# Two product tiles in one PSUM bank, and one matmul in each group cut in two

**Profile.** How to read it: one execution, slowest core, us unless ns; L and a number is a source line. 1 busy time by engine, 2 the same in 40 slices (tenths; PEclk the granted TensorE clock), 3 DMA queues, 4 the chain that set the end, 5 groups by cost and what they waited for, 6 DMA issues and landing times.

```text
span 2857.8 us, 57612 instructions
## 1 busy us (share of the span) xinstructions
PE 2683.5 (94%) x25522; PEld 2540.8 (89%) x25522; DVE 1842.0 (64%) x2396; ACT 1330.4 (47%) x1800; POOL 178.4 (6%) x167
## 2 busy tenths in 40 slices
PE   6999996888889999999999989999989999999997
PEld 1489995767778999999999989999989999999997
DVE  3787655766666767666866666557666556566655
ACT  1244434455345654355345555456555443343443
POOL 0121001111001000000000020000020000000001
PEclk9999997999989999999999999999999999999999
DMA  9766652222265466755766545442445555655552
GB/s 366 287 228 231 237 184 69 88 79 86 93 229 192 145 188 208 270 177 186 266 207 194 178 151 169 150 163 88 148 148 189 191 182 189 197 192 193 180 200 90
DMA packets 289274, 514.94 MB, mean 180 GB/s; under 512 B 10096, under 2 KB 122736, under 8 KB 288896
## 3 DMA queue, kind: packets, MB, share of 16 engines
q1 hardware_dynamic: 286016, 500.21, 52.4%
q0 software_dynamic: 2576, 7.96, 0.9%
q10 hardware_dynamic: 432, 3.07, 0.3%
HBM read 508.98 MB, written 2.10 MB: 179 GB/s over the span
## 4 chain that ended last, share of the span: by engine, by line
PE 80%; DVE 8%; ACT 6%; issue 3%; DMA 3%; POOL 0%; DVEq 0%; ACTq 0%; SPq 0%
PE ps L820 45%; PE ps L828 22%; ACT WHb L1269 2%; PE ps L722 2%; DMA RAWa<-in_ada_w 1%; PE ps L952 1%; PE ps L789 1%; DVE WLb L1803 1%; DMA RAWb<-in_ffn_w_out 1%; PE ps L752 1%; DVE ACCs L1786 1%; PE ps L968 1%; PE ps L1124 1%; PE ps L928 0%; PE ps L1032 0%
## 5 line engine op out<-in xcount | busy, mean ns | idle before, releaser
L820 PE MATMUL ps<-XB,WHb 128*128 128x256 f32 x4608 | 654.1, 284 | 29.4 <-issue 10.5
L820 PEld LDWEIGHTS ps<-XB,WHb 128*128 128x128 f32 x4608 | 589.6, 191 | 39.4 <-issue 18.5
L1803 DVE TENSOR_TENSOR WLb<-RAWb,WHb 128x2048 fp32r<-128x2048 f32 (+1 forms) x196 | 426.4, 2191 | 247.4 <-ACT WHb L1269 247.3
L1269 ACT ACTIVATE WHb<-RAWb 128x2048 fp32r<-128x2048 f32 (+1 forms) x196 | 357.7, 1837 | 313.6 <-PE ps L828 254.0
L1803 DVE TENSOR_TENSOR WLd<-RAWd,WHd 128x2048 fp32r<-128x2048 f32 x144 | 328.3, 2290 | 256.8 <-ACT WHd L1269 256.8
L1269 ACT ACTIVATE WHd<-RAWd 128x2048 fp32r<-128x2048 f32 x144 | 274.5, 1917 | 335.1 <-PE ps L828 335.1
L828 PE MATMUL ps<-XB,WLb 128*128 128x256 f32 x2304 | 366.9, 281 | 0.0
L820 PE MATMUL ps<-XD,WHd 128*128 128x256 f32 x2560 | 352.1, 280 | 9.0 <-issue 6.1
L820 PEld LDWEIGHTS ps<-XD,WHd 128*128 128x128 f32 x2560 | 320.4, 189 | 11.5 <-issue 7.1
L828 PEld LDWEIGHTS ps<-XB,WLb 128*128 128x128 f32 x2304 | 312.9, 190 | 0.0
L820 PE MATMUL ps<-FB,WHd 128*128 128x256 f32 x2048 | 277.2, 277 | 1.1 <-DVE R L1859 0.8
(11 more groups left out here) (331 smaller groups left out, 3468.7 us busy)
## 6 DMA issues: line engine op xcount, KB each, us to landing
RAWb<-in_ffn_w_in SPq DMA_DIRECT2D x168, 512.0 KB, 5.1
RAWd<-in_w_up SPq DMA_DIRECT2D x64, 1024.0 KB, 5.5
RAWd<-in_w_down SPq DMA_DIRECT2D x64, 1024.0 KB, 5.1
RAWa<-in_ada_w SPq DMA_DIRECT2D x48, 1024.0 KB, 7.1
RAWa<-in_rwkv_w_rkv SPq DMA_DIRECT2D x48, 1024.0 KB, 5.5
RAWb<-in_ffn_w_out SPq DMA_DIRECT2D x36, 1024.0 KB, 5.5
RAWs<-in_ada_w SPq DMA_DIRECT2D x24, 1024.0 KB, 5.0
RAWb<-in_ada_w SPq DMA_DIRECT2D x24, 1024.0 KB, 6.6
```

Source lines behind the costliest of these rows:

```text
L820: pe.matmul(banks[tile_bank[i]][:, z:z + T], WH[tag][:, w, o:o + P], acts(k)[:, z:z + T], start=(k == 0 and half == 0), stop=False, skip_g ...
L1269: act.activation(WH[tag][:, n % WN, 0:size], RAW[tag][:, slot_of[i], 0:size], ACT.Copy).then_inc(s_wh, 1)
L1803: dve.tensor_tensor(WL[tag][:, n % WN, 0:size], RAW[tag][:, slot, 0:size], WH[tag][:, n % WN, 0:size].bitcast(F32), ALU.subtract).then_inc ...
```

**Timings so far.**

| | us |
|---|---|
| median of 3 executions (2847.15 to 2854.38) | 2854.36 |
| span of the profiled execution | 2857.8 |
| TensorE matmuls busy (25,522) | 2683.5 (94%) |
| TensorE weight loads busy | 2540.8 (89%) |
| VectorE busy | 1842.0 (64%) |
| ScalarE busy | 1330.4 (47%) |
| TensorE's share of the chain that ended last | 80% |

**Computes.**

```python
# first block: RWKV-7 mixing, then an FFN with a causal convolution over 3 tokens
r, k, v = jnp.einsum("nbtd,nde->nbte", x_rkv, w_rkv)            # three 2048 x 2048 products
...
x = x + g_m * _rms(y @ w_o, norm_mix_post)
gate, val = jnp.split(_causal_dwconv(h @ w_in, conv_w, conv_b), 2, axis=-1)   # 2048 x 11008
f = (jax.nn.silu(gate) * val) @ w_out                           # 5504 x 2048
x = x + g_f * _rms(f, norm_ffn_post)
# second block: window attention beside HGRN-2, then an FFN with squared relu
proj = jnp.einsum("bsd,de->bse", rmsnorm(x, mix_pre_gain), w_in)              # 2048 x 5376
...
x = x + rmsnorm(mixed @ w_out, mix_post_gain)
u = jax.nn.relu(rmsnorm(x, mlp_pre_gain) @ w_up)                # 2048 x 8192
x = x + rmsnorm((u * u) @ w_down, mlp_post_gain)                # 8192 x 2048
```

**Patch.** The three products of a tile all go to the same 256 columns, and the tiles of a group share banks in pairs: tile 0 and 1 in the first bank, 2 and 3 in the next. Only the first matmul into a bank has `start`. A bank is freed by one semaphore that the product's reader raises (`read_out`), and evacuations work on 512 columns, two tiles at a time: one ScalarE copy, or one VectorE operation, without the add of two halves. In `p` and in the second FFN VectorE reads PSUM itself and multiplies by the row norm; in the first FFN ScalarE reads PSUM twice. In the last chunk of a group the two tiles of a pair alternate. In ten products, in the third chunk of each group, the first matmul is issued as two, of `cut` and 256 - `cut` columns.

```diff
+        gemms = [g_r, g_k, g_v, g_o] + [x for p in g_f for x in p] + [g_p, g_o2] + [x for p in g_m for x in p]
+        for gm in gemms:
...
+            for i in range(gm.tile0, gm.tile_end, 2):
+                b = next(b for b in by_age if b < {g_p: 6, g_r: 5}.get(gm, 7))
+                by_age.remove(b)
+                by_age.append(b)
+                tile_bank += [b, b]
+                tile_before += [in_bank.get(b), None]
+                in_bank[b] = gm.read_out(i + 2 - gm.tile0)
...
+            cut_at = {g_r: 128, g_k: 192, g_v: 64, g_f[0][0]: 128, g_f[1][0]: 64, g_f[2][0]: 192, g_m[0][0]: 128,
+                      g_m[1][0]: 32, g_m[2][0]: 224, g_m[3][0]: 160}
+
             def gemm(gm, acts, ready, limit, stage=None, hook=None):
...
                         def high(kk_, k, t, half):
                             i = gm.base[g] + t
-                            if half == 0 and k == 0 and tile_before[i] is not None:
-                                pe.wait_ge(s_ev, tile_before[i] + 1)
-                            o, z = kk_ * width + t * P, half * T
-                            pe.matmul(banks[tile_bank[i]][:, z:z + T], WH[tag][:, w, o:o + P],
-                                      acts(k)[:, z:z + T], start=(k == 0 and half == 0), stop=False,
-                                      skip_group_check=True)
+                            first = half == 0 and k == 0 and t % 2 == 0
+                            if first and tile_before[i] is not None:
+                                pe.wait_ge(*tile_before[i])
+                            o, z, x = kk_ * width + t * P, t % 2 * T, half * T
+                            cut = cut_at.get(gm, T) if (ci, kk_, t, half) == (2, 0, 0, 0) else T
+                            pe.matmul(banks[tile_bank[i]][:, z:z + cut], WH[tag][:, w, o:o + P],
+                                      acts(k)[:, x:x + cut], start=first, stop=False, skip_group_check=True)
+                            if cut < T:
+                                pe.matmul(banks[tile_bank[i]][:, z + cut:z + T], WH[tag][:, w, o:o + P],
+                                          acts(k)[:, x + cut:x + T], start=first, stop=False, skip_group_check=True)
 
                         def low(kk_, k, t):
                             i = gm.base[g] + t
-                            o = kk_ * width + t * P
+                            o, z = kk_ * width + t * P, t % 2 * T
                             last = k == chunks[-1]["ks"][-1]
-                            mm = pe.matmul(banks[tile_bank[i]][:, 0:T], WL[tag][:, w, o:o + P], acts(k)[:, 0:T],
+                            mm = pe.matmul(banks[tile_bank[i]][:, z:z + T], WL[tag][:, w, o:o + P], acts(k)[:, 0:T],
                                            start=False, stop=last, skip_group_check=True)
...
                         if g and ch is chunks[-1]:
-                            for t in range(nt):
+                            for t0 in range(0, nt, 2):
                                 for half in range(2):
                                     for kk_, k in enumerate(ch["ks"]):
-                                        high(kk_, k, t, half)
+                                        for t in range(t0, t0 + 2):
+                                            high(kk_, k, t, half)
                                 for kk_, k in enumerate(ch["ks"]):
-                                    mm = low(kk_, k, t)
+                                    for t in range(t0, t0 + 2):
+                                        mm = low(kk_, k, t)
...
             def evac_to(dst, stage=None):
                 def evac(gm, g):
-                    for t in range(n_tiles(gm, g)):
-                        i = gm.base[g] + t
-                        act.wait_ge(s_tile, i + 1)
-                        act.activation(dst(gm, g, t), banks[tile_bank[i]][:, 0:T], ACT.Copy).then_inc(s_evh, 1)
...
+                    for t in range(0, n_tiles(gm, g), 2):
+                        act.wait_ge(s_tile, gm.base[g] + t + 2)
+                        act.activation(dst(gm, g, t), b2(bank_of(gm, g, t)), ACT.Copy).then_inc(s_ev, 2)
...
             def accumulate(gm, g, first, end):
-                for t in range(first, end):
-                    i, d = gm.base[g] + t, to_r(gm, g, t)
-                    dve.wait_ge(s_tile, i + 1)
-                    dve.tensor_tensor(d, banks[tile_bank[i]][:, 0:T], d, ALU.add).then_inc(s_acc, 1)
-                    dve.wait_ge(s_acc, tally.up("acc"))
-                    dve.tensor_tensor(d, banks[tile_bank[i]][:, T:2 * T], d, ALU.add).then_inc(s_ev, 1)
+                for t in range(first, end, 2):
+                    d = to_r(gm, g, t)
+                    dve.wait_ge(s_tile, gm.base[g] + t + 2)
+                    dve.tensor_tensor(d, b2(bank_of(gm, g, t)), d, ALU.add).then_inc(s_acc, 2)
```

More of the change, by code:

```diff
@@ L97, in __init__, with read_out @@
         self.tile_end = i
+        self.sem, self.at = None, 0
+    def read_out(self, tiles):
+        return self.sem, self.at + tiles
 def two_blocks(nc, A):
@@ L225, in two_blocks @@
         s_wh, s_wl, s_used, s_tile = sem("wh"), sem("wl"), sem("used"), sem("tile")
-        s_evh, s_acc, s_ev = sem("evh"), sem("acc"), sem("ev")
+        s_ev, s_acc = sem("ev"), sem("acc")
         s_adp, s_row, s_rowc = sem("adp"), sem("row"), sem("rowc")
@@ L270, in two_blocks @@
         hV = Steps(sem("hV"), "ss mx nm dn rc".split())
+        tile_bank, tile_before, in_bank = [], [], {}
+        by_age, done = [], Tally()
+        for gm in gemms:
+            if gm in (g_r, g_o, g_f[0][0], g_o2):
+                by_age = list(range(7))
+            if gm is g_p:
+                by_age, bank6_read = [2, 3, 4, 5, 0, 1], in_bank[6]
+                gm.sem, name = s_ps, "ps"
+            elif gm in [f1 for f1, _ in g_f]:
+                gm.sem, name = s_cv, "cv"
+            elif gm in [f1 for f1, _ in g_m]:
+                gm.sem, name = s_um, "um"
+            elif gm in [f2 for _, f2 in g_f + g_m]:
+                gm.sem, name = s_acc, "acc"
+            else:
+                gm.sem, name = s_ev, "ev"
+            n = gm.tile_end - gm.tile0
+            gm.at = done.up(name, n) - n
+            for i in range(gm.tile0, gm.tile_end, 2):
[5 more added lines that the diff above has]
+                in_bank[b] = gm.read_out(i + 2 - gm.tile0)
         def ada_half_no(number, k):
@@ L283, in two_blocks @@
         chunk_done, n_used = {}, 0
-        for gm in [g_r, g_k, g_v, g_o] + [x for p in g_f for x in p] + [g_p, g_o2] + [x for p in g_m for x in p]:
+        for gm in gemms:
             for g, chunks in enumerate(gm.groups):
@@ L448, in fb, with bank_of, two @@
             return FB[:, k, :]
+        def bank_of(gm, g, t):
+            return banks[tile_bank[gm.base[g] + t]]
+        def two(gm, g, t):
+            j = gm.base[g] - gm.tile0 + t
+            return slice(j, j + 2)
         def to_r(gm, g, t):
-            return R[:, gm.base[g] - gm.tile0 + t, :]
+            return R[:, two(gm, g, t), :]
         def to_k(gm, g, t):
-            return K[:, gm.base[g] - gm.tile0 + t, :]
+            return K[:, two(gm, g, t), :]
         def to_v(gm, g, t):
-            return HV[:, gm.base[g] - gm.tile0 + t, 1:T + 1]
-        def to_pj(gm, g, t):
-            return PJ[:, p_slots[p_groups[g][t]], :]
+            return HV[:, two(gm, g, t), 1:T + 1]
         def n_tiles(gm, g):
@@ L609, in g_read @@
             if name == "p":
-                return s_ev, g_p.tile_end
+                return g_p.read_out(NP_)
             on_act = name.startswith(("it", "L5", "L6"))
@@ L615, in g_before @@
             u = G_USES.index(name) - 3
-            return g_read(G_USES[u]) if u >= 0 else (s_ev, g_p.tile0 + 40)
+            return g_read(G_USES[u]) if u >= 0 else g_p.read_out(40)
         bkv = BK[:, :, :].rearrange("p (g c) (s n) -> p g (c s) n", c=2, s=2)
@@ L644, in two_blocks @@
         first_banks = [tile_bank[g_o2.tile0 + t] for t in range(4)]
-        o_banks = [banks[b][:, :] for b in range(7) if b not in first_banks]
+        o_banks = [banks[b][:, :] for b in range(7) if b not in first_banks][:3]
         b_banks = o_banks + [banks[7][:, :]]
@@ L835, in gemm @@
                         if g and ch is chunks[-1]:
-                            for t in range(nt):
+                            for t0 in range(0, nt, 2):
                                 for half in range(2):
                                     for kk_, k in enumerate(ch["ks"]):
-                                        high(kk_, k, t, half)
+                                        for t in range(t0, t0 + 2):
+                                            high(kk_, k, t, half)
                                 for kk_, k in enumerate(ch["ks"]):
-                                    mm = low(kk_, k, t)
-                                if hook and t == nt // 2 - 1 and full:
+                                    for t in range(t0, t0 + 2):
+                                        mm = low(kk_, k, t)
```

(136 more changed lines are left out.)

2 lines of the change are left out of this document (removed).

**Outcome.** The kernel now needs 1.4% less time.

The changed kernel took 2809.83 us (median of 4, 2806.01 to 2815.12) against 2850.76 us (median of 4, 2846.77 to 2854.38) for the kernel before: 41 us less, a ratio of 0.9855 with a 95% interval of 0.9835 to 0.9876. The span of the profiled execution fell from 2857.8 to 2804.2 us, by 53.6 us; 31 more executions of the kernel before lay between 2838.83 and 2859.79 us, so its profiled execution was one of the longer ones.

What follows compares the result with a forecast made beforehand. The prediction took TensorE to bound the kernel nearly everywhere the change acts. Waits 15, product ends 2 and rate 20, less 3 for the cuts, made 34 us saved: 2820 us, range 2785 to 2846.

Steps and rivals of the forecast that it cites:

- both causes: In the large products: fewer TensorE waits on PSUM banks, and matmuls moved from the slower issue rate to the faster.
- both gains: Removed waits, 15 us plus 2 us at product ends, and 20 us from matmuls moved to the faster rate.
- TensorE bounds: Nearly everywhere the change acts, TensorE bounds; large products issue at two rates, 116.3 against 111.7 ns a matmul.
- The cut turns the rate: RWKV products and first FFN's up products: a cut in every group moves them to the fast rate, saving 20 us.
- a possible 30 for the rate: RWKV products and first FFN's up products: 6,432 matmuls at 4.6 ns each if all ran fast; two thirds taken.
- a shifted phase of weight loads against matmuls: How a cut in every group would move products to the fast rate; a guess that no row showed.
- The waits: TensorE's bank waits in R, PJ and UT: 15 us of 16.6 us would go, plus 2 us at product ends.
- listed bank waits: Bank waits ended by an evacuating add: 7.7 and 1.4 us (R), 5.4 us (PJ), 2.1 us (UT).
- Twice as many tiles before a bank must be read: PSUM banks: two tiles to a bank let twice as many stand unread; each tile also loses a 415 ns add.
- The cuts' price: 50 cuts in RWKV and both FFNs' products: put at 3 us lost, since two halves replace one whole.
- the upper bound of 6 us: Most that the 50 cuts could cost, from 115 ns for each matmul of 128 columns.
- The other side: Last 600 us and more fall to the slow rate, about 23 us lost, giving 2863 us; chance of slower 0.08.

**Why the prediction was right, and what it mis-sized.**

The forecast was 2820 us, 34 us faster, in a range of 2785 to 2846; the kernel took 2809.83, 41 us faster. Direction, place and both causes were right. That the total came within some 10 us is in part luck: both gains were put too low and the price of the cuts too, and the profiled pair of executions, from which the sizes below come, lies 53.6 us apart where the medians lie 41.

- **TensorE bounds, and its product stream has two rates at one granted clock.** It holds. A step, from the start of one matmul of 256 columns to the start of the next, each with its weight load, takes 113.3 or 117.8 ns. The main cause of the gain is twofold: steps at 118 ns fell from 8,475 to 1,458, at 4.4 ns each 31 us of the 55.2 us by which the product stream got shorter between the two profiled executions; the other 24 us are breaks of the stream that went away, above all waits for a PSUM bank, less the price of the cuts. The Trainium skill's page "TensorE: Matmul & The Clock Gate", section "Back-to-back issue gap", gives one figure for 256 columns, 262 cycles, which is 109 ns at 2.4 GHz, and calls it the gap of an isolated matmul; the traces show two figures in a stream with weight loads, both above it.
- **The cut turns the rate.** This was called a guess. It holds: with the 50 cuts taken out of the changed kernel it took 2833.43 us, 24 us more, and the first FFN ran at 172 matmuls in 20 us again. With the cuts put alone into the kernel before it took 2844.52 us, only 7.6 us less than 2852.10, and 3,929 steps at 118 ns were left, since bank waits set the rate anew. The forecast took 20 us of a possible 30 for the rate. In the products that it counted (r, k, v and the up products of the first FFN) 118 ns steps fell from 5,552 to 1,090, which is 20 us; the rest of the 31 lies in products that it left out, 7 us of it in the second FFN. As the reason it gave a shifted phase of weight loads against matmuls. The two rates do differ in it: in steady stretches a matmul starts 110 ns behind the weight load that started last before it where steps take 113 ns, and 114 or 115 ns where they take 118. No run shows whether the phase makes the rate or goes along with it.
- **The waits, put at 15 us and 2 us more for the ends of products: the term that was sized wrong.** The 16.6 us of listed bank waits all went (18.0 with three short rows more), but the list undercounts. A wait listed as 0.25 us of idle time cost 0.54 us: the matmul ahead of it counts as busy for 276 ns, while in the stream the next would have started after 113, and the first steps behind a wait are longer. Over all products, steps of 120 ns and more cost 67.2 us above the 113 ns rate before (412 steps, 113.9 us, less 412 x 113.35 ns) and 34.0 us in the changed kernel without cuts (283 steps, 66.1 us): 33 us, twice the term, in two profiled executions with nearly as many 118 ns steps (8,475 and 8,328). A little of it came back: the waits of the norms' matmuls for the squares that they sum (XX) grew from 7.5 us in the kernel before to 9.9 in the one without cuts and 11.2 in the full change. The Trainium skill's page "Perfetto Trace Analysis", section "Tensor Engine Instruction (MATMUL, LD_WEIGHTS)", says that the profiler computes a matmul's end and does not observe it; the 276 ns beside starts 113 ns apart agree.
- **Why the waits went.** Twice as many tiles before a bank must be read, as forecast: with the products confined to three banks, six tiles, the changed kernel took 2861.99 us, with 28.2 us of waits on one ScalarE read alone, although each evacuation was as short as in the full change. That read is the second one of the same bank, in the first FFN, so it also holds a bank longer than the single reads of the other products do.
- **The cuts' price, put at 3 us.** It was taken as half of the 115 ns that a matmul of 128 columns takes, since two halves replace one whole. A cut cost 0.13 us in the timeline, 6.5 us for 50: the price was too low by half, and the upper bound of 6 us did not hold either. Two halves with their two weight loads cost more than one whole by about a full matmul.
- **The other side: that cuts and new order would put the second FFN on the 118 ns rate.** The danger is real, but the cuts there avert it and do not cause it. Without the 16 cuts of the second FFN eight of ten executions landed at 2829 to 2839 us, and the profiled one ran nearly that whole part, 716 us, at 118.1 ns; two escaped, at 2811 and 2813 us.

The two parts need each other: the shared banks alone took 2833.43 us (19 less than 2852.10, with a 95% interval of 7 to 28), the cuts alone 7.6 us less, both 41. With few waits the stream keeps whatever rate it has, good or bad; without cuts that is left to chance, which fits that the shared banks alone scattered over 43 us (2813 to 2856, ten executions) and the full change over 9 (four executions). Why TensorE has the second rate, and what in a break decides, was not tried and stays open.

**What to carry to other kernels.**

When one engine is busy all the time, count its instructions in equal stretches at the same granted clock: two counts for the same work show a loss that no wait row lists. A wait in a pipelined matmul stream costs more than its idle time, here about twice as much, and can set the rate of the next 90 us, so buffer depth that removes short waits can be worth more than their sum. Once the stream has few breaks, make sure that it is not stuck at the worse rate, and judge such a change by many executions.

**What the runs showed of the hardware that was not expected.**

- The product stream's rate persists: up to 6,038 steps (716 us) at 118.1 ns without the second FFN's cuts, 6,038 steps in the same part at 113.7 ns on average without any cuts. Both streams ran at 113 ns ahead of the same kind of wait, on an activation tile (XD), 1.33 and 1.31 us long; the first left it at 118 ns, the second at 113.
- The two rates differ in the place of the weight loads: over all steady stretches of the six traces, a matmul starts 110 ns behind the weight load that started last before it at the 113 ns rate, and 114 or 115 ns behind it at the 118 ns rate, with next to no exception.
- At 118 ns about one weight load in three shows 192 ns, not 188, and the matmuls 281 ns, not 276.
- In the four traces with cuts, 18 of 27 cuts that fell inside a 118 ns stretch, with no wait beside them, ended it: all 6 at 128 columns, 6 of 7 at 64, 5 of 12 at 192, 1 of 1 at 32, 0 of 1 at 160. Of 150 in a 113 ns stretch 4 started a 118 ns one, each right behind a row of one-column matmuls, which did the same without a cut in the kernel before (at 411 us). So a cut pulls mostly one way.
